# The first input of a decoder layer in one load, its first weight tile on a second queue

### Which function is being tuned?

```python
h = rmsnorm(x, norm1_g)                       # x: 1 x 1024 x 1024
q, k, v, gate_b, gate_c, u = split(h @ w_in)  # six parts of 512 columns
attn = group_rmsnorm(dilated_attention(q / 8, k, v), attn_out_g, 8)
y = group_rmsnorm(gate_b * causal_dwconv(gate_c * u, mix_conv_w), conv_out_g, 8)
x = x + concatenate([attn, y]) @ w_out
h = rmsnorm(x, norm2_g)
gate, val = split(causal_dwconv(h @ ffn_up, ffn_conv_w))   # 2 x 2816 columns
x = x + (silu(gate) * val) @ ffn_down
return rmsnorm(x, final_norm_g)
```

### What does the change do?

The first 256 columns of x tile 0 and the norm1 vector are one new input, `head`, which SyncE's queue loads first; the rest of x tile 0 follows it. wv tile 0 is loaded by ScalarE's queue. VectorE makes both parts of wv tile 0, where ScalarE made the high one. The other parameters come behind all of x and wv. The square of x tile 0 is taken in two pieces. The warm-up has ten products in place of eight.

```diff
-WARM_UP = 8
+WARM_UP = 10
...
-        NPAR = 2 * KT + 5 * NJ + 3 * 2 * NI
+        NPAR = KT + 5 * NJ + 3 * 2 * NI
...
+        head = sb("head", [P, FIRST + KT])
+        g1 = head[:, FIRST:FIRST + KT]
...
+        def x_piece(k, part):
+            return head[:, 0:FIRST] if k == 0 and part == first_row[0] else x_raw[:, k % X_RING, part]
...
-                for part in (first_row if k == 0 else whole):
-                    sp.dma_start(x_raw[:, k % X_RING, part], xt[k][:, part]).then_inc(x_load(k, part)[0], 16)
+                part = first_row[1] if k == 0 else whole[0]
+                sp.dma_start(x_raw[:, k % X_RING, part], xt[k][:, part]).then_inc(x_load(k, part)[0], 16)
...
-            load_wv(0)
-            sp.dma_start(params[:], params_d).then_inc(params_in, 16)
+            sp.dma_start(head[:], head_d).then_inc(head_in, 16)
             load_x(0)
             for k in range(1, KT):
                 load_wv(k)
                 load_x(k)
+            sp.dma_start(params[:], params_d).then_inc(params_in, 16)
             load_wk(0)
...
+            act.dma_start(wv_raw[:, 0, :], wv[0]).then_inc(wv_in[0], 16)
             act.preload_act_table_set("natural_log_exp_and_others")
...
-                act.activation(wv_hi[:, n, :], wv_raw[:, n, :], ACT.Copy).then_inc(wv_hi_made, 1)
-                if k == 0:
-                    act.wait_ge(params_in, 16)
+                if k >= 1:
...
+                    act.activation(wv_hi[:, n, :], wv_raw[:, n, :], ACT.Copy).then_inc(wv_hi_made, 1)
                 for part in (first_row if k == 0 else whole):
-                    x = x_raw[:, k % X_RING, part]
                     act.wait_ge(*x_load(k, part))
-                    act.activation(h_hi[:, k, part], x, ACT.Copy, scale=g1[:, k:k + 1]).then_inc(h_hi_made, 1)
+                    act.activation(h_hi[:, k, part], x_piece(k, part), ACT.Copy, scale=g1[:, k:k + 1]).then_inc(h_hi_made, 1)
...
-                act.activation(x_sq[:, 0 if k == 0 else 1 + k % 2, :], x_raw[:, k % X_RING, :],
-                               ACT.Square).then_inc(x_squared, 2 if k == 0 else 1)
+                for part in (first_row if k == 0 else whole):
+                    act.activation(x_sq[:, 0 if k == 0 else 1 + k % 2, part], x_piece(k, part), ACT.Square).then_inc(x_squared, 1)
+            act.wait_ge(params_in, 16)
             split_wk(0)
...
-                dve.wait_ge(wv_hi_made, k + 1)
+                if k == 0:
+                    dve.wait_ge(wv_in[0], 16)
+                    dve.tensor_copy(wv_hi[:, 0, :], wv_raw[:, 0, :]).then_inc(wv_hi_first, 1)
+                    dve.wait_ge(wv_hi_first, 1)
+                else:
+                    dve.wait_ge(wv_hi_made, k)
```

More of the change, by code:

```diff
@@ L135, in ring_banks, with build_program @@
     return plan
-def build_program(nc, xt, xo, wv, wk, wa, wb, wd, params_d, gf, bias_d, half_log_d, halo_bias_d, out):
+def build_program(nc, head_d, xt, xo, wv, wk, wa, wb, wd, params_d, gf, bias_d, half_log_d, halo_bias_d, out):
     KT, _, S = xt.shape
@@ L175, in build_program @@
         mean_group = sb("mean_group", [P, P])
-        NPAR = 2 * KT + 5 * NJ + 3 * 2 * NI
+        NPAR = KT + 5 * NJ + 3 * 2 * NI
         params = sb("params", [P, NPAR])
[L178 to L182, removed]
+        g2 = params[:, 0:KT]
+        attn_g = params[:, KT:KT + NJ]
+        conv_g = params[:, KT + NJ:KT + 2 * NJ]
+        mix_w = params[:, KT + 2 * NJ:KT + 5 * NJ].rearrange("p (k j) -> p k j", k=3)
+        ffn_w = params[:, KT + 5 * NJ:NPAR].rearrange("p (k t) -> p k t", k=3)
+        head = sb("head", [P, FIRST + KT])
+        g1 = head[:, FIRST:FIRST + KT]
         mean_parts = sb("mean_parts", [P, P], F32R)
@@ L271, in build_program @@
         down_banks = [banks[6], banks[7]]
-        x_first = [sem(f"x_first{n}") for n in range(2)]
+        head_in, x_rest_in = sem("head_in"), sem("x_rest_in")
         x_in = [sem(f"x_in{n}") for n in range(X_RING)]
@@ L284, in build_program @@
         x_squared, ss_summed, ss_hi_made, ss_split = (sem(n) for n in ("x_squared", "ss_summed", "ss_hi_made", "ss_split"))
+        wv_hi_first = sem("wv_hi_first")
         v_step, v_full = sem("v_step"), sem("v_full")
@@ L334, in x_load @@
             if k == 0:
-                return x_first[first_row.index(part)], 16
+                return (head_in, x_rest_in)[first_row.index(part)], 16
             return x_in[k % X_RING], 16 * (k // X_RING + (k % X_RING > 0))
+        def x_piece(k, part):
+            return head[:, 0:FIRST] if k == 0 and part == first_row[0] else x_raw[:, k % X_RING, part]
         block = ctx.enter_context(nc.Block())
@@ L469, in _ @@
                 n = k % WV_RING
-                act.wait_ge(wv_in[n], 16 * (k // WV_RING + 1))
-                if k >= WV_RING:
-                    act.wait_ge(v_step, k - WV_RING + 1)
-                act.activation(wv_hi[:, n, :], wv_raw[:, n, :], ACT.Copy).then_inc(wv_hi_made, 1)
-                if k == 0:
-                    act.wait_ge(params_in, 16)
+                if k >= 1:
+                    act.wait_ge(wv_in[n], 16 * (k // WV_RING + 1))
+                    if k >= WV_RING:
+                        act.wait_ge(v_step, k - WV_RING + 1)
+                    act.activation(wv_hi[:, n, :], wv_raw[:, n, :], ACT.Copy).then_inc(wv_hi_made, 1)
                 for part in (first_row if k == 0 else whole):
-                    x = x_raw[:, k % X_RING, part]
                     act.wait_ge(*x_load(k, part))
-                    act.activation(h_hi[:, k, part], x, ACT.Copy, scale=g1[:, k:k + 1]).then_inc(h_hi_made, 1)
+                    act.activation(h_hi[:, k, part], x_piece(k, part), ACT.Copy, scale=g1[:, k:k + 1]).then_inc(h_hi_made, 1)
                 if k >= 3:
                     act.wait_ge(ss_summed, k - 2)
-                act.activation(x_sq[:, 0 if k == 0 else 1 + k % 2, :], x_raw[:, k % X_RING, :],
-                               ACT.Square).then_inc(x_squared, 2 if k == 0 else 1)
+                for part in (first_row if k == 0 else whole):
+                    act.activation(x_sq[:, 0 if k == 0 else 1 + k % 2, part], x_piece(k, part), ACT.Square).then_inc(x_squared, 1)
+            act.wait_ge(params_in, 16)
             split_wk(0)
@@ L632, in _ @@
                     dve.wait_ge(h_hi_made, m + 1 if k == 0 else pieces(k))
-                    dve.scalar_tensor_tensor(out=h_lo[:, k, part], in0=x_raw[:, k % X_RING, part], scalar=g1[:, k:k + 1],
+                    dve.scalar_tensor_tensor(out=h_lo[:, k, part], in0=x_piece(k, part), scalar=g1[:, k:k + 1],
                                              in1=h_hi[:, k, part].bitcast(F32), op0=ALU.mult, op1=ALU.subtract).then_inc(h_made, 1)
@@ L857, in _ @@
             early = range(FIRST // P)
-            for (made, h_part), (w_made, w_part) in (((h_hi_made, h_hi), (wv_hi_made, wv_hi)), ((h_hi_made, h_hi), (wv_made, wv_lo)),
+            for (made, h_part), (w_made, w_part) in (((h_hi_made, h_hi), (wv_hi_first, wv_hi)), ((h_hi_made, h_hi), (wv_made, wv_lo)),
                                                      ((h_made, h_lo), (wv_made, wv_hi))):
@@ L1095 @@
         "params": np.ascontiguousarray(np.concatenate(
-            [channels(np.asarray(a)) for a in (norm1_g, norm2_g, attn_out_g, conv_out_g, mix_conv_w, ffn_conv_w)], 1)),
+            [channels(np.asarray(a)) for a in (norm2_g, attn_out_g, conv_out_g, mix_conv_w, ffn_conv_w)], 1)),
         "gf": np.ascontiguousarray(np.asarray(final_norm_g)),
@@ L1104 @@
         first, half_log, halo = position_tables(S, core, DA // HD)
-        maps.append({"xt": turned, "xo": np.ascontiguousarray(turned[:, :, S - WIDE:].transpose(1, 0, 2)), **shared,
+        maps.append({"head": np.ascontiguousarray(np.concatenate([turned[0][:, :FIRST], channels(np.asarray(norm1_g))], 1)), "xt": turned, "xo": np.ascontiguousarray(turned[:, :, S - WIDE:].transpose(1, 0, 2)), **shared,
                      "bias": first, "half_log": half_log, "halo_bias": halo})
     nc = bacc.Bacc("TRN2", target_bir_lowering=False, num_devices=CORES, dynamic_dma_scratch_size=1024)
-    names = ("xt", "xo", "wv", "wk", "wa", "wb", "wd", "params", "gf", "bias", "half_log", "halo_bias")
+    names = ("head", "xt", "xo", "wv", "wk", "wa", "wb", "wd", "params", "gf", "bias", "half_log", "halo_bias")
     args = [nc.dram_tensor(f"in_{n}", maps[0][n].shape, mybir.dt.from_np(maps[0][n].dtype), kind="ExternalInput").ap()
```

### What does the profiler show before the change?

The page is one execution under the profiler, slowest core; times in us unless marked ns, Lnnn a source line. Parts: engine busy times, 40 slices in busy tenths (PEclk is TensorE's granted clock), DMA queues, the critical chain, the costliest instruction groups (busy, mean ns, idle before and its releaser), DMA issues.

```text
span 291.3 us, 4920 instructions; the slowest of 8 cores (287.8 to 291.3 us)
## 1 busy us (share of the span) xinstructions
PE 280.3 (96%) x1914; PEld 252.0 (87%) x1914; DVE 188.8 (65%) x429; ACT 120.0 (41%) x227; POOL 1.7 (1%) x12
## 2 busy tenths in 40 slices
PE   4899999999999999999999999999999999999992
PEld 4688888888888889789999999999999999999981
DVE  0584663458655648588965046998777777777772
ACT  2854551441433514436665254433423232323253
POOL 2000000000000000000000000000000000000000
PEclk9599999999999999999999999999999999999999
DMA  6986985001833645999309679999999998424001
GB/s 133 315 244 190 280 303 145 2 0 52 240 103 113 163 128 153 322 318 316 120 14 277 212 191 310 344 315 356 327 350 342 336 323 280 146 77 138 8 0 72
DMA packets 17046, 58.67 MB, mean 201 GB/s; under 512 B 1904, under 2 KB 2160, under 8 KB 17024
## 3 DMA queue, kind: packets, MB, share of 16 engines
q1 hardware_dynamic: 17024, 58.37, 64.8%
HBM read 57.84 MB, written 0.52 MB: 200 GB/s over the span
## 4 chain that ended last, share of the span: by engine, by line
PE 94%; DMA 2%; DVE 1%; ACT 1%; SPq 0%; issue 0%; ACTq 0%; DVEq 0%
PE bank L901 29%; PE bank L846 12%; PE bank L848 12%; PE bank L847 12%; PE score L901 12%; PE bank L998 3%; PE bank L985 2%; DMA x_raw<-in_xt 2%; PE score L968 1%; PE score L969 1%; PE score L965 1%; PE score L847 1%; PE score L846 1%; PE score L848 1%; PE score L863 1%; PE bank L1040 1%
## 5 line engine op out<-in xcount | busy, mean ns | idle before, releaser
L901 PEld LDWEIGHTS bank<-h_own,a_ring 128*128 128x128 f32 x256 | 30.8, 190 | 1.2
L901 PE MATMUL bank<-h_own,a_ring 128*128 128x132 f32 x256 | 30.9, 276 | 0.0
L901 PEld LDWEIGHTS bank<-h_norm,b_early 128*128 128x128 f32 x256 | 30.1, 191 | 0.6
L901 PE MATMUL bank<-h_norm,b_early 128*128 128x130 f32 x256 | 30.6, 275 | 0.0
L497 ACT ACTIVATE act_z<-z_g 128x128 f32<-128x128 f32 x22 | 6.8, 309 | 49.8 <-DVE z_g L665 49.8
L623 DVE TENSOR_TENSOR wd_lo<-wd_raw,wd_hi 128x1024 fp32r<-128x1024 f32 x22 | 26.8, 1219 | 0.1
L846 PE MATMUL bank<-h_hi,wk_hi 128*128 128x512 f32 x64 | 25.3, 395 | 0.0
L847 PE MATMUL bank<-h_lo,wk_hi 128*128 128x512 f32 x64 | 25.0, 390 | 0.0
L848 PE MATMUL bank<-h_hi,wk_lo 128*128 128x512 f32 x64 | 25.0, 390 | 0.0
L464 ACT ACTIVATE wd_hi<-wd_raw 128x1024 fp32r<-128x1024 f32 x22 | 23.0, 1044 | 0.0
L901 PE MATMUL score<-h_norm,b_early 128*128 128x130 f32 x192 | 22.9, 275 | 0.0
(11 more groups left out here) (165 smaller groups left out, 508.4 us busy)
## 6 DMA issues: line engine op xcount, KB each, us to landing
b_early<-in_wb SPq DMA_DIRECT2D x40, 512.0 KB, 9.6
wd_raw<-in_wd SPq DMA_DIRECT2D x22, 512.0 KB, 9.0
a_ring<-in_wa SPq DMA_DIRECT2D x16, 512.0 KB, 7.2
b_late<-in_wb SPq DMA_DIRECT2D x12, 512.0 KB, 10.7
x_raw<-in_xt SPq DMA_DIRECT2D x7, 512.0 KB, 5.1
wv_raw<-in_wv SPq DMA_DIRECT2D x8, 256.0 KB, 4.8
wk_raw<-in_wk SPq DMA_DIRECT2D x4, 512.0 KB, 5.9
x_own<-in_xo SPq DMA_DIRECT2D x1, 528.0 KB, 8.1
```

Source lines behind the costliest of these rows:

```text
L901: ins = pe.matmul(p, tile[:, k, :], rhs(k), start=first and k == ks[0], stop=last and k == ks[-1])
```

### How long did it take before?

| | before |
|---|---|
| runs, us | 292.94, 312.57, 313.04 (median 312.57) |
| span of the profiled execution, slowest core (2) | 291.3 us |
| spans of the eight cores | 287.8 to 291.3 us |
| TensorE matmul busy | 280.3 us (96%) |
| VectorE, ScalarE busy | 188.8 us, 120.0 us |
| TensorE share of the chain that ended last | 94% |
| DMA share of that chain | 2% |

### Faster or slower?

The edit saved 1.3% of the run time.

The changed kernel took 289.84 us (median; 288.96 us at the lowest) against 293.55 us for the kernel before. The ratio is 0.9872, with a 95% interval of 0.9851 to 0.9893: 3.7 us faster.

The account below looks back on a forecast made before the run. TensorE was taken to bound nearly the whole span. Main products from 9.3 us plus 2.5 us delay gave 11.8 against 12.5, 0.7 us won; counting on 1.1 us from 292.9 gave 291.7 us, range 289.3 to 293.6.

Parts of the forecast that it names:

- the arrival: Second piece of x, issued about 0.9 us earlier, has its low part at about 9.3 us, when main products can start.
- the change acts at the start: Nearly the whole span is TensorE work, so the change can only act on the first 14 us.
- the end of the warm-up at 5.3: Early products no longer wait for x but for the longer warm-up, which ends near 5.3 us.
- the step that fails is the clock: Main products from 9.3 us run about 5 us at half rate behind a hole, a delay of 2.5 us.
- a hole of 1.4 us: TensorE idles about 1.4 us between early products, over by 7.9 us at half rate, and the main products.
- if the clock stays up, 3 us are won: Alternative case for the main products: no half-rate stretch, 3 us won instead of 0.7 us; no separate chance given.
- the 1.1 us counted on: Gain expected on the slowest of eight cores, little more than the 0.7 us won with the half-rate stretch.
- core 4 of before: Core read as having no hole: main products at full rate from 9.95 us, span 3.5 us shorter.

### Why was the prediction right in direction and wrong in size?

The forecast was 291.7 us, 1.2 us under the lowest time of before; the change brought 3.7 us.

**The main cause.** The second piece of x (768 of the 1024 columns of its first tile) arrives earlier, because neither the parameters nor the first weight tile are ahead of it on its queue. In the mean of the cores ScalarE's high part of it starts at 5.86 us where it started at 8.24, and the main products at 8.05 us where they started at 10.47. With the parameters and the weight tile both put back ahead of it, and all else of the change kept, the ratio to the kernel before was 0.998 (0.9946 to 1.0015), where the whole change had 0.9872 (0.9851 to 0.9893), and the main products started at 10.14 us: most or all of the gain was gone. With the parameters alone put back the ratio was 0.9944 and the main products started at 9.04 us, with the weight tile alone 0.9954 and 8.73 us. So by the starts both count. How the gain in time divides between them is open: these partial runs were made on a chip of lower clock, where the whole change was not run, and the nearest to it there, the change with eight warm-up products, had 0.9915 (0.9879 to 0.9951), which the intervals of both overlap.

**What the arrival consists of.** The second piece is issued at 1.18 us instead of 2.13, which is 0.95 us. The other 1.4 us of the 2.4 is transfer: from its issue to the high part 6.1 us before (8.24 − 2.13) and 4.7 us after (5.86 − 1.18). In the kernel before, the DMA engines moved 100 GB/s between 4 and 5 us in the mean of the cores, with rows of 672 and 1024 bytes next on the queue; after, 323 GB/s. With the parameters back ahead but the weight tile still on ScalarE's queue the same window had 316 GB/s; with both on one queue, 124. That the short rows, one load behind the other with nothing beside them, make the gap fits all four, but it is not shown: no run changed the length of the rows alone.

The Trainium skill, page "DMA: Bandwidth & Descriptors", section "Issuing engines are not separate DMA queues", says that issuing from several engines only saves the issue time, as all share the same DMA engines. With the weight tile alone back on the queue that nearly holds: 0.46 us of its 0.7 us is the issue. Where short rows were queued the second queue may have done more: 316 against 124 GB/s, in two kernels which also differ in whether the parameters or the first piece of x come first.

**Right: the change acts at the start, and its gain reaches the end.** It was said that nearly all of the span is TensorE's and that what the start gains is kept. The slowest core's main products start 2.0 us earlier (11.37 to 9.36), and the first eighteen of them take 0.9 us less (5.23 to 4.34): 2.9 of the 3.1 us by which its span is shorter. In the mean of the cores it is 2.4 and 1.2 us, and the spans are 3.5 us shorter (290.3 to 286.8).

**Close for the slowest core, too timid for the rest: the arrival.** The low part of the second piece was to let the main products start at 9.3 us, by reading two cores of before that had happened to get their data early. The slowest core started at 9.36; the other seven at 7.5 to 8.6. On the slowest core the closeness is partly luck. The low part was done at 9.07 us, and the early products, which had waited for the first weight tile until 6.67 us where the end of the warm-up at 5.3 was forecast, ended last. The issue was counted, but the gap in the transfers, which was in the traces of seven of the eight cores, was not.

**Wrong: the step that fails is the clock.** It was said that a hole of 1.4 us opens before the main products and puts them at half rate for 5 us, a delay of 2.5 us on the slowest core, so that only about 1 us of 3 is left. The price was read from core 3 of before, which idled for 1.34 us before its main products and then ran them at half rate. But there the granted clock fell from 1.00 to 0.50 at 8.42 us, while the early products ran, and the hole opened only at 8.64; on core 7 the clock fell at 8.38 us and a hole of 0.79 us opened at 9.13. So that hole was not what brought the half rate down on them. Both cores had been idle for 2.15 and 2.40 us earlier, ahead of their early products, an idle time which the change cut to 0 to 1.03 us. That this idle time brought the fall fits both, but no run changed it alone. After the change the holes were 0 to 1.1 us. Behind the one of 1.10 us the products stepped by 0.23 us, and the granted clock stayed at 1.00 on every core over the first 18 us. The slowest core had no hole, and two of its main products stepped by 0.43 us, against six before; at 0.20 us each that is a gain of 4 × 0.20 = 0.8 us, where a loss of 1.1 us (2.5 − 1.43) was forecast. The case named beside it, "if the clock stays up, 3 us are won", is the one that came.

Two smaller slips: 292.9 less the 1.1 us counted on is 291.8, not 291.7; and core 4 of before, taken as the core without a hole, has a span 3.2 us shorter than that of core 3, with which it was compared (3.5 is against core 2).

**How long a hole may be is not settled.** With the old order of loads and ten warm-ups, one core had a hole of 3.34 us and half-rate products behind it, another a hole of 2.48 us and full-rate products. With the changed kernel on another chip, holes of 1.33 and 1.22 us were followed by full-rate products too.

**The clock alone, without the arrival.** With 20 warm-up products in the kernel before, nothing else changed, the time was the same (ratio 0.9998, 0.9982 to 1.0014), though the slowest core's span was 0.9 us shorter. So the clock is by the traces the smaller part, 1.2 us of 3.6 in the mean of the cores, and a longer warm-up by itself does not win it in the time.

### To carry to other kernels

Ask what lies ahead of the first data on its queue, in issues and in row length, before asking about bytes: 84 KB of parameters, nearly all of which nobody needs yet, and a weight tile that another queue can load held the main products up by 2.4 us in a 291 us kernel. Read all cores at the start, not the slowest alone, and look for a window in which the DMA engines are busy and move little. Before a half-rate stretch is booked as the price of the hole in front of it, look at the time at which the granted clock fell, on more than one core: here it had fallen before the hole opened.

### What was not expected of the hardware?

- The DMA engines moved only 100 GB/s for a microsecond while they were busy 64% of it (means of eight cores, 4 to 5 us), and 323 GB/s at 97% with the same first data in another order.
- The length of the hole just before does not tell the clock: behind holes of 1.10 us (after) and 2.48 us (old order of loads, ten warm-ups) TensorE was at the 2.4 GHz level, behind holes of 0.79 and 1.34 us (before, cores 7 and 3) and of 1.91 us (20 warm-ups) it was at the 1.2 GHz level for 3.4 to 5 us. On cores 7 and 3 it had fallen before the hole.
- In the records the granted clock is 1.00 while products still step by 0.43 us (core 6 after, 6.7 to 10.2 us), so at the start the spacing of the products is the surer sign of the rate.
- Twelve more warm-up products shortened the slowest span by 0.9 us and not the time; what lies outside the span grew from 1.77 to 2.62 us, and the traces do not show why.
